# Three rounded products in place of one full-precision product, for the first feed-forward block

**Profile.** The page is one execution under the profiler, slowest core; times in us unless marked ns, Lnnn a source line. Parts: engine busy times, 40 slices in busy tenths (PEclk is TensorE's granted clock), DMA queues, the critical chain, the costliest instruction groups (busy, mean ns, idle before and its releaser), DMA issues.

```text
span 627.0 us, 11914 instructions; the slowest of 8 cores (603.6 to 627.0 us)
## 1 busy us (share of the span) xinstructions
PE 545.3 (87%) x5035; PEld 395.0 (63%) x5035; DVE 414.5 (66%) x864; ACT 268.4 (43%) x452; POOL 51.7 (8%) x89
## 2 busy tenths in 40 slices
PE   0185599998999999979999999999897888999895
PEld 0152399984455556445557777868675676787774
DVE  2432163314699999957789876489686669567775
ACT  2642622322431013214434654599256444555532
POOL 0001303002000103000010111300300000000000
PEclk9996598998999999969999999999899998999999
DMA  7969503019454378894646766737898487687840
GB/s 252 309 202 260 190 1 101 1 46 317 152 205 156 135 269 284 266 337 153 222 147 237 229 246 241 218 135 238 244 293 276 141 276 239 214 272 250 279 180 37
DMA packets 59426, 129.34 MB, mean 206 GB/s; under 512 B 3316, under 2 KB 6980, under 8 KB 59373
## 3 DMA queue, kind: packets, MB, share of 16 engines
q1 hardware_dynamic: 54589, 114.32, 55.1%
q0 software_dynamic: 4496, 14.06, 7.3%
q10 hardware_dynamic: 288, 0.20, 0.2%
HBM read 127.06 MB, written 1.51 MB: 205 GB/s over the span
## 4 chain that ended last, share of the span: by engine, by line
PE 67%; DMA 20%; ACT 5%; DVE 3%; issue 2%; POOL 2%; SPq 0%; ACTq 0%
PE ps L613 14%; DMA ring<-w 9%; PE ps L752 8%; PE ps L628 6%; PE ps L788 6%; PE ps L790 5%; PE ps L789 5%; DMA ring<-w_in 5%; PE ps L609 4%; PE ps L620 3%; PE ps L1119 2%; PE ps L941 2%; PE ps L672 2%; DMA ring<-w_ada 2%; DMA x<-x_keys 2%
## 5 line engine op out<-in xcount | busy, mean ns | idle before, releaser
L1257 ACT ACTIVATE hi<-ring 128x1024 fp32r<-128x1024 f32 x108 | 111.6, 1057 | 74.5 <-PE ps L790 74.1
L1779 DVE TENSOR_TENSOR ring_lo<-ring,hi 128x1024 fp32r<-128x1024 f32 x108 | 127.0, 1219 | 18.7 <-ACT hi L1257 14.6
L613 PE MATMUL ps<-ring,h_own 128*128 128x512 f32 x192 | 87.1, 608 | 0.0
L1760 DVE SCALAR_TENSOR_TENSOR conv<-apad,wdwT,conv 128x166 f32<-128x166 f32 x240 | 73.7, 384 | 0.0
L613 PEld LDWEIGHTS ps<-ring,h_own 128*128 128x128 f32 x192 | 36.5, 194 | 46.0 <-issue 45.9
L1717 DVE TENSOR_SCALAR_CACHE_REDUCE rel<-score,cand 128x1024 f32<-128x1024 f32 x31 | 39.7, 1279 | 1.1
L628 PE MATMUL ps<-ring,h_e 128*32 128x128 f32 x960 | 31.6, 287 | 6.3 <-DMA ring<-w_in 6.3
L788 PE MATMUL ps<-hi,t_hi 128*128 128x512 f32 x88 | 35.5, 404 | 1.7 <-DVE ring_lo L1779 1.5
L790 PE MATMUL ps<-ring_lo,t_hi 128*128 128x512 f32 x88 | 34.3, 390 | 0.0
L789 PE MATMUL ps<-hi,t_lo 128*128 128x512 f32 x88 | 34.3, 390 | 0.0
L628 PEld LDWEIGHTS ps<-ring,h_e 128*32 128x32 f32 x960 | 26.9, 115 | 11.7 <-DMA ring<-w_in 7.5
(11 more groups left out here) (424 smaller groups left out, 1024.7 us busy)
## 6 DMA issues: line engine op xcount, KB each, us to landing
ring<-w_in SPq DMA_DIRECT2D x17, 2048.0 KB, 12.6
ring<-w SPq DMA_DIRECT2D x16, 2048.0 KB, 10.3
ring<-w_ada SPq DMA_DIRECT2D x8, 2048.0 KB, 11.1
w_row<-w_ada POOLq DMA_DIRECT2D x16, 512.0 KB, 5.5
x<-x_keys SPq DMA_DIRECT2D x4, 1024.0 KB, 14.1
ring<-w_pb SPq DMA_DIRECT2D x2, 2048.0 KB, 11.7
ring<-w_pa SPq DMA_DIRECT2D x2, 2048.0 KB, 7.8
ring<-w_pc SPq DMA_DIRECT2D x2, 2048.0 KB, 9.7
```

The costliest lines, as they stand in the source:

```text
L613: last = nc.tensor.matmul(out, stationary(k), weights(k), start=(k == 0), stop=(k == n - 1))
L1257: nc.scalar.activation(hi[piece][:, :], ring[:, i % RING, PIECE * piece:PIECE * (piece + 1)], ACT.Copy).then_inc(hi_ok, 1)
L1760: ins = nc.vector.scalar_tensor_tensor(conv[:, k, :], line, tap, conv[:, k, :], ALU.mult, ALU.add)
L1779: nc.vector.tensor_tensor(ring_lo[:, at, on], ring[:, at, on], hi[piece][:, :].bitcast(F32), ALU.subtract).then_inc(lo_ok, 1)
```

**Starting point.**

| | before |
|---|---|
| timed runs | 642.81, 638.8, 639.9 us |
| profiled execution, its own time | 629.04 us |
| span in the profile, slowest core (core 1) | 627.0 us |
| spans of the 8 cores | 603.6 to 627.0 us |
| PE busy | 545.3 us, 87% |
| DVE busy | 414.5 us, 66% |
| ACT busy | 268.4 us, 43% |
| ACT rounding of one piece (L1257) | 108 times, mean 1057 ns |
| DVE remainder of one piece (L1779) | 108 times, mean 1219 ns |
| chain that ended last | PE 67%, DMA 20%, ACT 5%, DVE 3% |
| granted TensorE clock, 476.8 to 490.3 us, core 1 | 1.00 of full |

**Task.**

```python
h2 = rms_norm(x, W['g_norm2']) * (1 + sc2) + sh2
f = jnp.square(jax.nn.relu(h2 @ W['w_1'] + W['b_1'])) @ W['w_2'] + W['b_2']
x = x + g2 * f
```

**Change tried.**

`W1_0` joins the list of split blocks. Its rounding goes to ScalarE, three pieces ahead of the squares of the own rows and one behind them. Its remainder goes to VectorE: two pieces after the reciprocal of the own rows' root, one after VectorE's shifts, one after the remainder of the activations. TensorE waits for both halves of the activations (`h2_split`) and then makes the three products. The ring buffer is released by `o_used`, piece by piece.

```diff
-SPLIT = [... n[:2] in ("W1", "W2") and n != "W1_0"]
+SPLIT = [... n[:2] in ("W1", "W2")]
...
-                if name == "W1_0":
-                    return h_mm_a, 1
...
-            for n in range(KT):
-                k = n // 2 + KT // 2 * (n % 2)
-                pe.wait_ge((h2_eva, h2_evd)[n % 2], n // 2 + 2)
-                last = nc.tensor.matmul(ps[:, 0, :], h2_a[:, k, :], slot("W1_0")[:, k, :], start=(n == 0), stop=(n == KT - 1))
-            last.then_inc(h_mm_a, 1)
             pe.wait_ge(a_evd, G_IDX["WO1"] - NPROJ + 1)
             pe.wait_ge(h2_split, 2)
+            split_product("W1_0", ps[:, 0, :], (t_hi, t_lo))
             for j in range(NFF):
...
             ins.then_inc(h2_eva, 1)
+            high("W1_0", range(0, 3))
             row_squares(0, x_a)
+            high("W1_0", range(3, PIECES))
             row_root(0)
             row_scaled(0, m_a[:, :, :], x_a[:, :, :])
...
             one_over_root(0, 2)
+            low("W1_0", h_mm_b, 1, range(0, 2))
             dve.wait_ge(x2_tr, 2)
             for k in range(KT // 2, KT):
                 shifted(h2_a[:, k, :], ...).then_inc(h2_evd, 1)
+            low("W1_0", h_mm_b, 1, range(2, 3))
             dve.wait_ge(h2_split, 1)
             nc.vector.tensor_tensor(t_lo[:, :, :], h2_a[:, :, :], t_hi[:, :, :].bitcast(F32), ALU.subtract).then_inc(h2_split, 1)
...
             def hidden_own(j):
-                if j == 0:
-                    dve.wait_ge(h_mm_a, 1)
-                else:
-                    dve.wait_ge(o_used, PIECES * (R_IDX[f"W1_{j}"] + 1))
+                dve.wait_ge(o_used, PIECES * (R_IDX[f"W1_{j}"] + 1))
...
+            low("W1_0", h_mm_b, 1, range(3, PIECES))
             dve.wait_ge(res_ld, 16 * 2 * (1 + STRIPS) + 16 * STRIPS)
             hidden_sample(0)
             hidden_own(0)
```

More of the change, by code:

```diff
@@ L103 @@
 SPLIT_IN = ("GL2", "GL3", "GL4", "GL5")
-SPLIT = [n for n in STREAM if n in BRANCH or n in SPLIT_IN or n[:2] in ("W1", "W2") and n != "W1_0"]
+SPLIT = [n for n in STREAM if n in BRANCH or n in SPLIT_IN or n[:2] in ("W1", "W2")]
 R_IDX = {n: i for i, n in enumerate(SPLIT)}
```

**Outcome.** New time over old: 1.0148, so slower.

The kernel became slower, by about half a per cent. Two comparisons with the kernel before are on record. The first, 18 runs of each, gave a ratio of 1.0148, with a 95% interval of 1.0088 to 1.0207.

The account below looks back on a forecast made before the run. One chain of dependent steps, from output projection through normalisation and first feed-forward product to weight transfers awaiting released buffers, was taken as the bound. Product end 495.9 instead of 490.2 us: 639.9 + 5.7 = 645.6 us; predicted 645.7, range 642.5 to 650.

Parts of the forecast that it names:

- within 1%: Whole kernel: time changes by no more than 1% from before; chance 0.52.
- slower by over 1%: Whole kernel: time rises by more than 1% from before; chance 0.44.
- A shorter product saves 1.4 us on TensorE: First feed-forward product: 24 rounded matmuls take 5.75 us, as on the next block, instead of 7.15 us; saves 1.4 us.
- The roundings delay the chain by 3.7 us, as ScalarE has no gap: Normalisation of own rows: four ScalarE conversions, 3.88 us, about 0.2 us hidden before the square root; +3.7 us.
- The rival, that other cores hide them: Other cores: ScalarE slack before the squares hides the conversions, leaving only the shorter product, 638.5 us; no separate chance given.
- The product has to wait for the remainder of the activations, ready 3.3 us after the old product's start: Product start: waits for the remainder ending at 486.41 us, not the shifted tiles at 483.07 us; 490.1 us with roundings.
- VectorE's new pieces fit its idle time: VectorE: 1.2 us pieces fit idle time, two during scaling and transposes, one beside the conversion of the activations.
- The terms add up to 5.7 us: Product's end: 490.1 + 5.75 = 495.9 us instead of 490.2, so +5.7 us.
- Nothing behind absorbs the delay: After the product: the chain's 9.60 us transfer starts on the second block's release, which moves too; the full +5.7 us remains.
- Longer idle of TensorE could lower its clock and add one or two us: TensorE: longer idle could lower its clock and add one or two us more, outside the 645.6 us sum.

**Why the prediction was right, and which term it had too small.**

The forecast was 645.7 us from 639.9, that is +5.8 us or 1.009, "within 1%" a little more likely than "slower by over 1%". Measured were, in two comparisons, 1.0148 (1.0088 to 1.0207) and 1.0053 (1.0011 to 1.0094). The first can be worked out from only three of the 18 runs of the kernel before, the fastest; the second, on 14 of 23, is the better one. The direction was right, and so was the path: new work of ScalarE and a longer wait lengthen one chain of dependent steps. The size of that chain was not. From the end of the last residual to the eviction of the first own feed-forward product (here called the stage), the rise was 7.8 us in the mean of eight cores (12.5 to 20.3 us) and not the forecast 5.7, because TensorE's clock fell. That the total came so near the forecast is in part luck: by the better ratio it rose by 3.4 us, less than forecast, though the stage grew by more.

The main cause is the order of dependence at this point. The chain of residual, squares, root, scaling, transposes, shifts and product has no slack, and the change put four roundings of ScalarE into it, and a longer wait ahead of the product; both leave TensorE idle for about 4 us, and its clock falls. Where the 7.8 us come from, by stage means: with the roundings left out and TensorE kept busy by extra matmuls the stage took 15.3 us; with the roundings put back (busy, 17.8 us) 2.5 more; with the extra matmuls taken away (20.3 us) 2.5 more. Taken in the other order the roundings are 3.0 us and the clock 2.0. The rest, 15.3 - 12.5 = 2.8 us, is about what the rest of the change makes: the wait for the remainder of the activations (3.4 us) and for VectorE's remainders of the weights (0.9 us), less the shorter product (1.4 us).

- *A shorter product saves 1.4 us on TensorE.* It did so only at the full clock: kept busy, TensorE needed 5.8 us for it, as forecast. As changed it took 7.2 to 8.6 us, as long as the float32 product's 7.15 us or longer. This term of the sum was mis-sized, and its gain was lost whole.
- *The roundings delay the chain by 3.7 us, as ScalarE has no gap.* The squares began 2.8 us later and the scaling 3.4 us later on all eight cores, in the changed kernel and in the kernel before with the roundings alone. Close, 0.3 us too much: the three pieces ahead of the squares cost 2.8 us, and of the fourth, ahead of the root, 0.4 us was hidden and not 0.2. The rival, that other cores hide them, is refuted.
- *The product has to wait for the remainder of the activations, ready 3.3 us after the old product's start.* Held: with this wait alone in the kernel before, the product began 3.4 us later. That alone lengthened the stage by 6.0 us and the kernel to 1.0059 (1.0025 to 1.0094), because the product itself went from 7.15 to 9.95 us on core 1.
- *VectorE's new pieces fit its idle time.* So in the changed kernel; without the roundings two of them delayed VectorE's shifts by 0.9 us. The cost was hidden behind another, not absent.
- *The terms add up to 5.7 us.* As written they give 5.6. At the full clock that was nearly right: with TensorE kept busy the stage of the changed kernel was 5.3 us longer than before.
- *Nothing behind absorbs the delay.* Up to the second own product this is shown: its eviction came 14.2 us after the first before and 14.0 us after the change, on all eight cores. Up to the end it is open. The table gives, for each kernel, how much longer than in the kernel before the stage was in its profile and the mean span of the eight cores was over the compared runs; the scatter leaves each of these span differences uncertain by 1.5 to 2 us.
- *Longer idle of TensorE could lower its clock and add one or two us.* This stood outside the sum, and it is the missing term. On core 1 the granted clock went from 1.00 to 0.50 after 3.76 us without a matmul and stayed there through the transposes and nine products. With matmuls in the two gaps it stayed at 1.00 and the stage fell by 2.5 us. So it belonged in the sum, at 2.5 us: 5.7 + 2.5 = 8.2 us against 7.8 measured.

| kernel | stage, longer by | mean span, longer by | ratio |
|---|---|---|---|
| changed, second comparison | 7.5 us | 5.2 us | 1.0053 |
| changed, TensorE kept busy | 5.3 us | 2.9 us | 0.9993 |
| changed, roundings left out | 4.7 us | 2.8 us | 1.0000 |
| before, with the longer wait alone | 6.0 us | 4.9 us | 1.0059 |
| before, with the roundings alone | 5.4 us | 4.6 us | 1.0035 |
| changed, roundings left out, TensorE kept busy | 2.8 us | 2.9 us | 1.0060 |

The two levels seen in this stage are 1.2 and 2.4 GHz (0.50 and 1.00 of full). The Trainium skill says of this, in "TensorE: Matmul & The Clock Gate", section "Part 1: The HAM clock gate (the "warmup" mystery)", that "the default state is throttled, and activity releases the throttle". The traces agree: with extra matmuls that compute nothing the granted clock on core 1 stayed at 1.00 from the transposes to the end of the product, and the stage went from 20.3 to 17.8 us.

**What to carry to other kernels.**

Before a product is made cheaper for TensorE, ask what it waits for: here a saving of 1.4 us of matmul time was bought with 3.4 us on ScalarE inside a chain without slack and 3.4 us of later start. Price a wait that leaves TensorE idle for about 4 us with the work behind it at half speed too; here that was 2.5 us more. Where a whole run scatters by a per cent, measure the stage between two points of the trace on every core: here its mean repeated within 0.3 us (20.3 and 20.1 us), while the ratio of the totals came out as 1.0148 and 1.0053. And ask of a ratio how many runs stand on each side of it.

**What the runs showed of the hardware.**

The clock fell after short stretches in the middle of dense work. In the changed kernel the transposes stood behind 3.76 us without matmuls on core 1, and ran wholly or in part at half speed on seven of eight cores (1.4 to 1.94 us instead of 1.06). On the eighth, core 5, the clock had fallen already for the sample product (granted 0.52, 3.52 us instead of 1.95); it was back at 1.00 for the transposes and fell again in the second gap. Of 24 products on core 1 the first nine were slow. Even the 2.2 us gap ahead of the sample product was followed by a slow one (3.4 to 3.6 us instead of 1.95, granted 0.52 on cores 3 and 5) on three of eight cores before the change, and this is why those three took 13.3 us in the stage and not 12.0.
